# The last FFN slab of a two-layer encoder visits its token tiles in reverse order

## The diff under test

In the last layer's last slab the turns go over the tiles 4, 3, 2, 1, 0 instead of 0 to 4. The final norm, its buffers and its stores follow the same order, and so tile 0 with 256 columns uses H and ends the kernel. All other slabs and the first layer keep their order. ScalarE and VectorE run through the same list of turns; their edits are like the one shown for TensorE.

```diff
 TILES = [0, 1, 2, 3, 4]
+LAST_TILES = [4, 3, 2, 1, 0]
 PREV = [None, 0, 1, 2, 3]
...
+def ffn_turns(l):
+    return [(j, i) for j in range(6) for i in (LAST_TILES if l + 1 == DEPTH and j == 5 else TILES)]
+
+
+def norm_order(tag):
+    return LAST_TILES if tag == ('n2', DEPTH - 1) else TILES
+
+
+def before(tag, i):
+
+    p = norm_order(tag).index(i)
+    return norm_order(tag)[p - 1] if p > 0 else None
...
         def Y(i, kc):
 
-            if i < 4:
+            if i != LAST_TILES[-1]:
                 return BW[:, 4096 + kc % 4 * 1024:5120 + kc % 4 * 1024].bitcast(F32)
             return Ht[:, kc * 1024:kc * 1024 + 1024].bitcast(F32)
...
             def ffn(l):
 
-                turns = [(j, i) for j in range(6) for i in TILES]
+                turns = ffn_turns(l)
                 ffn_piece(l, 0, 0, 0)
                 norm_sums(l, 4, ('n1', l))
                 for t, (j, i) in enumerate(turns):
                     for fc in range(1, FFN_SLABS[j][1]):
                         ffn_piece(l, j, i, fc)
-                        if fc == 1 and j == 5 and i > 0:
-                            norm_sums(l, i - 1, ('n2', l))
+                        if fc == 1 and t > 0 and turns[t - 1][0] == 5:
+                            norm_sums(l, turns[t - 1][1], ('n2', l))
...
-            norm_sums(DEPTH - 1, 4, ('n2', DEPTH - 1))
+            norm_sums(DEPTH - 1, LAST_TILES[-1], ('n2', DEPTH - 1))
...
                 for kc in kcs:
-                    if i < 4 and (i, kc) >= (0, 4):
-                        dve.wait_ge(y_out[kc % 4], (i, kc - 4) if kc >= 4 else (i - 1, kc + 4))
+                    if kc >= 4 and i != LAST_TILES[-1]:
+                        dve.wait_ge(y_out[kc % 4], (i, kc - 4))
+                    elif i not in (LAST_TILES[0], LAST_TILES[-1]):
+                        dve.wait_ge(y_out[kc % 4], (before(('n2', DEPTH - 1), i), kc + 4))
...
-            after_ffn(DEPTH - 1, 4, range(8))
+            after_ffn(DEPTH - 1, LAST_TILES[-1], range(8))
...
-            for i in TILES:
+            for i in LAST_TILES:
                 t0, t1 = tt(DEPTH - 1, i)
                 for kc in range(8):
                     sp.wait_ge(dve_done, ('y', i, kc))
...
             for s in range(4):
-                sp.wait_ge(y_out[s], (4, 4 + s))
+                sp.wait_ge(y_out[s], (LAST_TILES[-1], 4 + s))
```

More of the change, by code:

```diff
@@ L720, in squares @@
                 t0, t1 = of_norm(tag, i)
-                if i > 0:
-                    act.wait_ge(mm_done, ('sum', tag, i - 1))
+                if before(tag, i) is not None:
+                    act.wait_ge(mm_done, ('sum', tag, before(tag, i)))
                 for kc in range(8):
@@ L883, in ffn @@
                         silu(l, j, i, fc)
-                        if fc == 1 and j == 5 and i > 0:
-                            norm_2(l, i - 1)
+                        if fc == 1 and t > 0 and turns[t - 1][0] == 5:
+                            norm_2(l, turns[t - 1][1])
                     if t + 1 < len(turns):
@@ L902, in norm_2 @@
             def norm_2(l, i):
-                rstd(i, ('n2', l), ('sum', ('n2', l), i), h_before(l, 'n2', PREV[i]))
+                rstd(i, ('n2', l), ('sum', ('n2', l), i), h_before(l, 'n2', before(('n2', l), i)))
             act.wait_ge(prm_in, 'prm')
@@ L956, in _ @@
                 ffn(l)
-            norm_2(DEPTH - 1, 4)
+            norm_2(DEPTH - 1, LAST_TILES[-1])
         @block.vector
@@ L1079, in ffn @@
                         gated_up(l, j, i, fc, t % 2)
-                        if j == 5 and i > 0:
-                            after_ffn(l, i - 1, {1: range(3), 2: range(3, 6), 3: range(6, 8)}[fc])
+                        if t > 0 and turns[t - 1][0] == 5:
+                            after_ffn(l, turns[t - 1][1], {1: range(3), 2: range(3, 6), 3: range(6, 8)}[fc])
                     if t + 1 < len(turns):
```

## The program it belongs to

```python
def rms_norm(x, g):
    xf = x.astype(jnp.float32)
    y = xf * lax.rsqrt(jnp.mean(xf * xf, axis=-1, keepdims=True) + RMS_EPS)
    return (y * g.astype(jnp.float32)).astype(x.dtype)
...
    h2 = rms_norm(x, norm2_g)
    gt, up = jnp.split(h2 @ w_ffn_in, 2, axis=-1)
    return x + (jax.nn.silu(gt) * up) @ w_ffn_out
...
    hcat = rms_norm(hcat, final_norm_g)
    return hcat[:, N_META:]
```

## Where the time went without the edit

| | |
|---|---|
| median of 3 runs (lowest to highest) | 2139.43 us (2131.77 to 2141.99) |
| profiled execution | 2133.19 us |
| its span, slowest of 8 cores | 2131.7 us |
| spans of the 8 cores | 2104.1 to 2131.7 us |
| busy: TensorE, VectorE, ScalarE | 1961.5, 1247.6, 814.1 us |
| TensorE busy in 2040 to 2060, 2060 to 2080, 2080 to 2100 us | 20.00, 19.89, 19.89 us |

### Its profile

How to read it: one execution, slowest core, us unless ns; L and a number is a source line. 1 busy time by engine, 2 the same in 40 slices (tenths; PEclk the granted TensorE clock), 3 DMA queues, 4 the chain that set the end, 5 groups by cost and what they waited for, 6 DMA issues and landing times.

```text
span 2131.7 us, 36864 instructions; the slowest of 8 cores (2104.1 to 2131.7 us)
## 1 busy us (share of the span) xinstructions
PE 1961.5 (92%) x13037; PEld 1064.9 (50%) x13168; DVE 1247.6 (59%) x1413; ACT 814.1 (38%) x1387; POOL 668.4 (31%) x439
## 2 busy tenths in 40 slices
PE   5999799787989999999999989899879899999997
PEld 3444455334545565565554445544454556565563
DVE  2366798878465344344534658899946644434355
ACT  3666555455231111111555655555533111111144
POOL 1155688667200000010004557777832000000000
PEclk9999999998999999999999989999979999999999
DMA  9244898996943033071222449899788123033012
GB/s 201 57 86 82 145 159 150 120 161 126 253 70 60 1 60 60 1 122 28 80 79 52 77 89 156 155 155 168 137 205 161 16 45 60 1 60 60 1 51 109
DMA packets 389265, 205.80 MB, mean 97 GB/s; under 512 B 300128, under 2 KB 366816, under 8 KB 389088
## 3 DMA queue, kind: packets, MB, share of 16 engines
q1 hardware_dynamic: 339696, 127.84, 29.2%
q0 software_dynamic: 49392, 75.60, 22.1%
HBM read 182.85 MB, written 23.10 MB: 97 GB/s over the span
## 4 chain that ended last, share of the span: by engine, by line
PE 76%; DVE 7%; issue 5%; DMA 4%; ACT 3%; SPq 2%; POOL 1%; DVEq 0%; ACTq 0%; POOLq 0%
PE psb L628 27%; PE psb L643 15%; PE psb L418 5%; PE psb L612 4%; PE psb L403 4%; DVE X L1011 4%; PE psb L526 4%; PE psb L547 3%; PE psb L496 3%; PE psb L469 3%; SPq L1305 2%; PE psb L533 2%; PE psb L556 2%; DMA MIX<-w_in 2%; PE psb L390 1%
## 5 line engine op out<-in xcount | busy, mean ns | idle before, releaser
L1011 DVE TENSOR_TENSOR_SCAN X<-X,psb 128x656 f32<-128x656 f32 (+16 forms) x264 | 619.0, 2374 | 129.2 <-ACT X L810 129.2
L628 PE MATMUL psb<-H,MIX 128*128 128x512 bf16 (+3 forms) x3476 | 621.2, 337 | 2.3
L628 PEld LDWEIGHTS psb<-H,MIX 128*128 128x128 bf16 x3520 | 344.4, 98 | 267.1 <-issue 0.2
L1174 POOL TENSOR_TENSOR X<-X 128x272 bf16<-128x272 f32 (+16 forms) x198 | 389.6, 1970 | 192.7 <-DVE X L1011 115.4
L872 ACT ACTIVATE FB<-psb 128x384 f32<-128x384 f32 (+3 forms) x220 | 112.3, 513 | 695.0 <-PE psb L628 670.5
L1052 DVE TENSOR_TENSOR MIX<-FB,psb 128x384 bf16<-128x384 f32 (+3 forms) x220 | 127.9, 582 | 415.6 <-PE psb L628 412.5
L643 PE MATMUL psb<-MIX 128*128 128x384 bf16 (+3 forms) x1748 | 316.6, 339 | 14.0 <-DVE MIX L1052 13.4
L810 ACT ACTIVATE X<-psb 128x800 f32<-128x800 f32 (+10 forms) x356 | 289.1, 833 | 86.5 <-PE psb L469 44.8
L1064 DVE TENSOR_TENSOR X<-X,psb 128x384 f32<-128x384 f32 (+3 forms) x480 | 273.3, 582 | 50.4 <-PE psb L643 32.1
L643 PEld LDWEIGHTS psb<-MIX 128*128 128x128 bf16 x1760 | 173.3, 99 | 150.0 <-issue 15.0
L1204 POOL DMA_DIRECT2D MIX<-w_ffn_in x24 | 21.2, 889 | 660.9 <-PE psb L643 624.4
(11 more groups left out here) (101 smaller groups left out, 1521.4 us busy)
## 6 DMA issues: line engine op xcount, KB each, us to landing
WB<-w_gates POOLq DMA_DIRECT2D x32, 768.0 KB, 7.6
MIX<-w_ffn_in POOLq DMA_DIRECT2D x20, 1024.0 KB, 11.8
MIX<-w_ffn_out POOLq DMA_DIRECT2D x10, 1024.0 KB, 17.3
X<-xT SPq DMA_DIRECT2D x4, 2048.0 KB, 32.7
X<-xT SPq DMA_DIRECT2D x4, 1536.0 KB, 22.2
MIX<-w_in POOLq DMA_DIRECT2D x4, 1024.0 KB, 31.0
WB<-w_out POOLq DMA_DIRECT2D x4, 1024.0 KB, 12.3
x_spill<-X SPq DMA_DIRECT2D x2, 2048.0 KB, 7.7
```

The costliest lines, as they stand in the source:

```text
L628: ins = e.matmul(PS(b[gu], 0, t1 - t0), lhsT=MIX[:, o_:o_ + 128], rhs=H(kc, t0, t1), start=kc == 0, stop=kc == 7)
L1011: e.tensor_tensor_scan(out=left, data0=left, data1=PS(7, 0, 1, 0, nq).to_broadcast([nq, n]), initial=1.0, op0=ALU.mult, op1=ALU.add).then_ ...
L1174: e.tensor_tensor(out=weights(u, hh, nq)[:, 0:n], in0=stick(u, nq)[:, hh, 0:n], in1=stick(u, nq)[:, hh, 1:n + 1], op=ALU.subtract).then_in ...
```

## On the chip

The edit cost 0.61% of the run time.

The changed kernel took 2154.53 us (median of 9 runs), the kernel before 2140.12 us beside it. The ratio is 1.0061, with a 95% interval of 1.0037 to 1.0085: slower by about 13 us. In three of the nine runs the cores of one die ran slower at a lower clock; the other six lie between 2145.82 and 2162.29 us, and every ratio here is taken from undisturbed runs alone.

The account below looks back on a forecast made before the run. TensorE was taken to bound the kernel where the change acts. The ending's 3.3 us saved less 2.3 us of added waits gave about 1 us saved: 2138.4 us, within 2131 and 2144, 96% within 0.5%.

Parts of the forecast that it names:

- the local sum: Last slab and ending: 3.3 us saved less 2.3 us of added waits, so about 1 us saved.
- The ending: Serial chain over the last tile after the last down projection: with 256 instead of 512 columns, about 3.3 us less.
- eight scalings: In the ending, on the last tile: 5.39 us with 512 columns, 3.5 us with 256, so about 1.9 us less.
- The rest: Ending without scalings: add, square, Ln and Exp 0.9 us less together, closing matmul and smaller store some 0.5 us.
- the smaller last store: End of the kernel: together with the closing matmul, some 0.5 us less by estimate.
- The wait in the last turn: TensorE before the last down projection: 6.8 us chain against 3.5 us of pieces, waiting about 3.3 us, 2.0 us more.
- The wait that I put at 0.3 us: One turn before the last: normalizing 512 columns behind pieces of 384 may add 0.3 us.
- The other way to a loss: VectorE's store waits stretch the last wait past 5 us and open another of 1.5 us one turn earlier: 2141.5 us.
- merely put in another order: TensorE's work in the last slab is only reordered, so only its waits and what follows its last matmul count.

## Review

### Why the prediction was wrong

Forecast were 2138.4 us within 2131 and 2144, a saving of 1 us; measured were 2154.53 us and a ratio of 1.0061, about 13 us slower, and the lowest of the nine runs, 2145.82 us, already lay above the range. The direction of the local sum, and the range, both failed. Of the 13 us, 2.9 are the change's own cost, where it acts; some 10 lie elsewhere, and their cause stays open.

**The main cause, as far as it is the change's, is the last turn.** There VectorE and ScalarE normalize tile 1 (384 columns) ahead of the gating multiplies that the down projection needs, and TensorE has only two pieces of 256 columns to run meanwhile. TensorE waited 3.73 us ahead of the last down projection, where it had waited 1.36 us, and on most cores its clock then fell to 1.2 GHz for a part of it, so that the projection took 5.32 us instead of 3.65 us. With tile 1's normalization moved behind the gating multiplies and adds, the wait was 0.68 us, the projection took 3.65 us on every core, and the stretch from the second layer's first FFN addition to the end fell from 475.0 to 472.6 us, against 471.9 us before the change.

**The ledger on core 6 of the two profiled executions.** Waits of the last slab for a gating multiply: 4.3 us in place of 1.36, +3.0. The fallen clock: +1.7. The column sums: +0.9. The last tile's sum runs while TensorE waits for adds and squares anyway, so it costs nothing there. Before, that hid a sum of 512 columns (1.74 us of TensorE's time), and now it hides one of 256 columns (0.87 us). The ending after the last down projection: 2118.7 to 2131.7 us before, 2150.8 to 2160.8 us after, so 12.9 and 10.0 us, -2.9. That makes +2.7 us, and the stretch measured 471.9 and 474.8 us; 0.2 us are left over.

**The ending: right, a little off in size.** I expected 3.3 us less for a last tile of 256 columns, and it lost 2.9. Its eight scalings went from 5.39 to 3.25 us, a little more than the 1.9 us I gave them. The rest gave 0.8 us of the 1.4 I had put down: what precedes the scalings (add, square, column sum, Ln, Exp) went from 4.90 to 3.82 us, but from the last scaling to the end it took 2.90 us, where it had taken 2.65 us; the smaller last store, which I had counted on, saved nothing.

**The wait in the last turn: right mechanism, size short.** I had set tile 1's normalization, 6.8 us from the table load to the third gating multiply, against two pieces of 3.5 us, and expected a wait of 3.3 us; it was 3.7. The two measured 7.0 and 3.66 us, and the load began 0.25 us after the pieces, the projection 0.15 us after the multiply. The wait that I put at 0.3 us, behind the normalization of 512 columns, was 0.23 us; the 0.36 us one turn later I had put at nothing.

**The other way to a loss that I had named did not come.** It was that VectorE's waits for the stores of the scaled tile stretch the last wait past 5 us. VectorE waited for such stores 0.5 us in all from 2065 us on, 0.15 us of it in the last turn. That this case would have cost 2.1 us, near the measured 2.9, is coincidence.

**The step that failed.** I counted a wait only for its own length and took the matmuls behind it at full clock, because the kernel before showed a wait of 1.36 us followed by a projection at full clock (7.07 us for 32 matmuls of 512 columns). The longer wait cost 1.67 us more through the clock. I also treated TensorE's work as merely put in another order, while 0.87 us of column sum came out of hiding. These two terms, 0.7 us more of waits and 0.4 us less from the ending turn -1 us into +2.7.

**The range failed on something else.** The local 2.9 us are 0.14% of the kernel, and 0.61% was measured. Repeated, the same code stood at 1.0031 (1.0008 to 1.0054) and 1.0010 (0.9989 to 1.0032), and an unchanged copy of the kernel before at 1.0019 (0.9991 to 1.0047). The metric takes the slowest of eight cores, and in the first layer's attention a core may lose 15 to 20 us or not. There the slowest core of the first profiled execution after the change spent 466.3 us, against 444.0 us for the slowest one before. That core is no fair example: it ran at a granted clock of 0.81 from 40 to 190 us, and 15.7 of the 29.1 us by which its span grew had come up by the 111th scan. The instructions up to the last slab are the same, and the count of cores over 440 us in that stage was 2, 2 and 4 in three profiled executions of the kernel before and 5, 4, 4 and 2 in four of the changed one. So some 10 us of the first measurement are not explained by anything that the change does locally; chance among the cores is the likelier source, but a share of the changed program is not excluded. I had drawn the range from three runs of the kernel before, 10 us apart, as if they bounded the next measurement as well.

On the clock the Trainium skill (TensorE: Matmul & The Clock Gate, Part 1: The HAM clock gate) says that the array has a busy state at 2.4 GHz and an idle one at 1.2 GHz, set by how busy the engine has been recently, and that the point at which the full clock is released varies from run to run. The traces agree on the two levels, and show the fall of the clock to vary too: waits of nearly the same length, 3.73 and 3.70 us, were followed by 5.32 us on one core and by 3.65 us on another, and 29 of 32 cores in four profiled executions paid for it.

### What to carry to other kernels

A smaller tile at the end shortens the serial ending, but it also shortens what covers the normalization of the tile before it: compare that chain (here 7 us from the load of the Ln table to the third gating multiply) with the pieces that run beside it (here 3.7 us) before reordering, and give a TensorE wait of several microseconds a price beyond its own length. When the smallest tile comes last, its predecessor's normalization should come behind its gating multiplies; here that took back 2.3 of the 2.9 us. For a change of this size read the stretch where it acts on all cores of the trace: its medians repeated within 0.7 us for each kernel, while the ratio of the whole kernel moved by 0.5%, some 11 us, from measurement to measurement.

### What the runs showed of the hardware

- TensorE's clock fell after waits of 3.7 to 4.4 us on 29 of 32 cores, and after none of the 24 waits of 0.7 us in the kernel with the normalization moved. In three profiled executions of the kernel before, waits of 1.36 to 1.84 us did it on none of 24 cores.
- In the first profiled execution after the change, cores 6 and 7 had a granted clock of 0.81 from 40 to 190 us, and the same cores 1.00 in the kernel before; they entered the first layer's attention 5 us later than the others (90.3 and 90.7 us, the others 84.1 to 85.4). This is a level between the two that the last turn shows. In the nine other profiled executions it came once, on cores 0 and 1 for 15 us from 549 us on, with the normalization moved. Single runs in which the mean clock of just two neighbouring cores was low came with the kernel before and its copy as well: 2165.01 us with 0.953 and 0.958 on cores 0 and 1, and 2161.44 us with 0.952 and 0.956; whether it was this level there is not known.

These are the stretches of core 6, after and then before, and of core 0 in the execution with the normalization moved:

```profile
40.00:190.00 150.00, 147.51 (x847) 68.21 (x858) 63.91 (x82) 82.88 (x169) 48.99 (x56) 0.81 0.38 74
```

```profile
40.00:190.00 150.00, 143.99 (x984) 72.51 (x998) 77.25 (x89) 94.48 (x189) 58.89 (x62) 1.00 0.45 88
```

```profile
548.70:563.80 15.10, 15.10 (x74) 7.84 (x73) 6.62 (x13) 5.23 (x11) 3.41 (x3) 0.81 0.98 256
```

- DMA engines can be busier and move less: 38 GB/s at a share of 1.45 on core 0 against 171 GB/s at 0.88 on core 2, in the same 10 us of one execution of the kernel before, with the transposes of attention weights landing after 13.9 instead of 4.4 us. What sets this off on some cores, mostly those of even number, stays open.
